# Six low weight halves of the odd layer's input projection, made by adding DMAs

## The chip, the cores and the metric

The kernel runs on one core of one Trainium2 chip. The metric is the device time of one execution in microseconds (us). The engines are TensorE (PE; its weight loads are PEld), VectorE (DVE), ScalarE (ACT), GpSimd (POOL) and SyncE (SP). Each runs its own instructions strictly in the order of the program and waits on semaphores for the others. Columns and waits of the profile name them by the short forms.

## The reference

A trunk of two layers over 512 tokens of width 1024, float32. Each layer applies a token mixer, cross-attention to 256 memory tokens and a squared-ReLU MLP, each followed by a layer norm with a scaled residual. The change lies in the mixer of the odd layer:

```python
p = h @ od_w_in[j]                                   # (512, 1024) @ (1024, 3600)
y_c = _conformer_conv(p[..., :o1], ...)              # sigmoid gate, causal conv of 31 taps, LayerNorm, SiLU
y_d = _mamba2_ssd(p[..., o1:o2], p[..., o2:o3], p[..., o3:], ...)   # conv of 4 taps, SSD in chunks of 128
mix = jnp.concatenate([y_c, y_d], axis=-1) @ od_w_out[j]
```

## The kernel before, in words

**Products in three parts.** A float32 product x @ w is made as hi*hi + lo*hi + hi*lo: each operand is split into a high half, which is its value rounded to TensorE's fp32r type, and a low half, which is the operand less its high half. The weights come as a stream of chunks of 128 x 1024 floats (512 KB). For each chunk SyncE loads the raw floats into one of three raw slots (`w_raw`, L546), ScalarE copies them into a high slot (`w_hi`, L1610, which counts up `w_hi_done`), VectorE subtracts the high from the raw into a low slot (`w_lo`, L2186, which counts up `w_split`), and TensorE multiplies. In this stage there are three high and three low slots, so chunk c can be split once chunk c-3 has been used (`chunk_done`). SyncE reloads a raw slot when `w_split` says that the low half of its last chunk is made.

**The odd layer's input projection** is the stage `in1`: 29 chunks, called chunk 0 to chunk 28 here, each giving one tile of 128 features x 512 tokens in a PSUM bank. For each chunk TensorE (`feature_major`, product at L795) runs sixteen products with the high weights, then waits for the low half (L799), then runs eight products with it. Chunks 0 to 7 are the conformer's gates and values in turn, 8 the step sizes, 9 to 20 the inputs of the short convolution, 21 to 28 the output gate. Between some chunks TensorE does small work of the mixer: before 15 the transposes of the step sizes, before 20 to 23 eight transposes each.

**ScalarE's loop over the chunks.** Turn i first splits chunk i+2 (its high half, once chunk i-1 is done), then waits for chunk i to be done, takes its bank (a sigmoid, or for chunks 9 to 20 the first tap of the short convolution, `ssd_first`, L2006), then makes three products of the conformer's 31-tap convolution (`conf_product`, L1988 and L1992; from turn 3 on, products 3(i-3) to 3(i-3)+2), then for turns 10 to 21 the SiLU of the tile before (`ssd_gate`, L2023). Turn 8 also has the small chain of the step sizes, with its function table loads. A product goes to one of two buffers, and ScalarE waits until POOL has added the product before last.

**POOL's loop.** The conformer's 31 taps of a channel tile are shared: ScalarE makes 14 products per tile, of which the first goes straight to the sum, POOL adds the other 13 (L715) one by one and counts them in `added`, VectorE does the rest. There are four channel tiles, so 56 products and 52 additions.

**VectorE's loop** does the other taps, three steps of the short convolution per tile, and in each turn the low half of chunk i+2. A bank is given back to TensorE when the short convolution on it is finished.

Everything is in an order written out by hand; no planner moves instructions.

Of the kernel before, what the change touches and what calls it, by code (L numbers as in the profile page):

```python
# [16 lines left out]
ALU = mybir.AluOpType  # L17
# [52 lines left out]
FIRST = {}  # L70
_n = 0
# [51 lines left out]

LN_ORDER = [(0, 1, 2, 3), (0, 2, 1, 3), (0, 1, 2, 3)]


# [13 lines left out]
_n = 0  # L140
# [95 lines left out]
def build(nc, x_tok, x_feat, mem_feat, weights, vectors, lora, lru_w, ln_rows, out):  # L236
    with ExitStack() as ctx:
# [256 lines left out]
        def bank(stg, i):  # L494
            return ps[BANK[stg, i]]

        def of(stg, suffix, n):


            return S(FAMILY[stg] + suffix), BEFORE[stg] + n  # L500
# [29 lines left out]
        @block.sync  # L530
        def _(sp):
            sp.dma_start(stage[:, 0:2], x_feat[:, 0:2]).then_inc(part_in[0], 16)
            sp.dma_start(w_raw[:, 0], weights[0]).then_inc(landed[0], 16)
            for i in range(1, 4):
                sp.dma_start(stage[:, 2 * i:2 * i + 2], x_feat[:, 2 * i:2 * i + 2]).then_inc(part_in[i], 16)
            sp.dma_start(w_raw[:, 1], weights[1]).then_inc(landed[1], 16)
            sp.dma_start(vec[:], vectors).then_inc(S("vec_in"), 16)
            sp.dma_start(lora_sb[:], lora).then_inc(S("const_in"), 16)
            sp.dma_start(lru_sb[:], lru_w).then_inc(S("const_in"), 16)
            ln_at = {FIRST["out0"] + 6: 0, FIRST["up0_0"] + 2: 1, FIRST["out1"] + 4: 2,  # L540
                     FIRST["out1"] + 9: 3, FIRST["up1_0"] + 2: 4}
            blocks_at = {FIRST[f"up{l}_{q}"] + 2: QUARTERS * l + q for l in range(2) for q in range(QUARTERS)}
            for c in PLAIN[2:]:
                if RAW_PREV[c] is not None:
                    sp.wait_ge(S("w_split"), RAW_PREV[c] + 1)
                sp.dma_start(w_raw[:, RAW[c]], weights[SOURCE[c]]).then_inc(landed[RAW[c]], 16)  # L546
                if c in blocks_at:
                    d = blocks_at[c]
                    l, q = divmod(d, QUARTERS)
                    if q == 0:  # L550
                        sp.wait_ge(S("pv_mm"), 8 * (l + 1))
                    for name in FREED_BY:
                        if q:
                            sp.wait_ge(S("w_split"), FIRST[f"down{l}_{q - 1}"] + FREED_BY[name] + 2)
                        n = B_BLOCK[name]
                        two = weights[DOWN_SOURCE[d] + n:DOWN_SOURCE[d] + n + 2].rearrange("c p w -> p c w")
                        sp.dma_start(b_raw[:, n:n + 2], two).then_inc(part_in[n // 2], 16)
                if c == FIRST["out0"] + 5:
                    sp.wait_ge(S("ro_mm"), 2)
                    sp.dma_start(h[:], x_tok).then_inc(S("h_moved"), 16)  # L560
                if c in ln_at:
                    n = ln_at[c]
                    if n == 0:
                        sp.wait_ge(S("mix_done"), 1)
                    if n:
                        sp.wait_ge(S("h_ready"), NT * n)
                    sp.dma_start(gb[:], ln_rows[n:n + 1].to_broadcast([P, 2, D])).then_inc(S("gb_in"), 16)
                if c == FIRST["in1"] + 8:
                    sp.wait_ge(*of("lnt0_2", "_mm", KD))
                    sp.dma_start(spill, h[:]).then_inc(S("h_moved"), 16)  # L570
                if c == FIRST["out1"] + 2:
                    sp.wait_ge(S("h_moved"), 32)
                    sp.wait_ge(*made("sy", 8))
                    sp.dma_start(h[:], spill).then_inc(S("h_moved"), 16)
            sp.wait_ge(S("w_split"), FIRST["up1_3"] + 8)
            sp.dma_start(last_rows[:], ln_rows[5:6].to_broadcast([P, 2, D])).then_inc(S("gb_in"), 16)
            for t in range(NT - 1):
                sp.wait_ge(S("rows_shifted"), t + 1)
                sp.dma_start(out[:, t], h[:, t]).then_inc(S("stored"), 16)
            for half in range(2):  # L580
                part = slice(half * HALF, half * HALF + HALF)
                sp.wait_ge(S("out_rows"), half + 1)
                sp.dma_start(out[:, NT - 1, part], h[:, NT - 1, part]).then_inc(S("stored"), 16)
            sp.wait_ge(S("stored"), 16 * (NT + 1))
# [3 lines left out]
        def _(pool):  # L588
# [60 lines left out]
            pool.memset(small[:, 250:251], GN_EPS).then_inc(S("masks"), 1)  # L649

            def r_times_k(b):
                pool.wait_ge(S("r_k"), b + 1)
                pool.tensor_tensor(BON[b][:], p0[:, 2 * b:2 * b + 2, PAD:PW], p0[:, 4 + 2 * b:6 + 2 * b, PAD:PW],
                                   ALU.mult).then_inc(S("r_rk"), 1)
# [52 lines left out]
            for j in range(4):  # L707
# [4 lines left out]
                for n in range(1, POOL_TAPS):  # L712
# [3 lines left out]
                        .then_inc(S("pool_add"), 1)  # L716
                    pool.wait_ge(S("pool_add"), added)
            pool.wait_ge(S("h_moved"), 32)
            pool.wait_ge(S("s_dtee"), 1)
            for n in range(6):  # L720
# [50 lines left out]
        def _(pe):  # L771
# [12 lines left out]
            def feature_major(stg, count, xhi, xlo, n, ready_hi=None, ready_lo=None, first_alone=False, last_tile=None,  # L784
# [12 lines left out]
                def low_weights(i):  # L797

                    pe.wait_ge(S("w_split"), c0 + i + 1)  # L799
                    for k in range(KD):  # L800
# [12 lines left out]
                if first_alone:  # L813

                    begin(0)
                    for m in range(KD // 2):
# [7 lines left out]
                        if m == 0:  # L824
                            pe.wait_ge(S("w_split"), c0 + 1)
                        for k in two:
# [3 lines left out]
                elif ready_hi:  # L830

                    begin(0)
                    for k in range(KD + 1):
                        if k < KD:
                            pe.wait_ge(*ready_hi(k))
                            product(0, k, hi_slot, xhi, first=k == 0)
                            if k == 0:
                                pe.wait_ge(S("w_split"), c0 + 1)
                            product(0, k, lo_slot, xhi)
# [18 lines left out]
            def token_major(stg, tiles, kts, xhi, xlo, ready=None, between=None, by_token=False, slot=range(12)):  # L858
# [3 lines left out]
                for half in range(2):  # L862
# [10 lines left out]
                    for i in range(n_half - together):  # L873
                        pe.wait_ge(S("w_hi_done"), c0 + i + 1)
                        for k in (2 * i, 2 * i + 1):
# [4 lines left out]
                            for t in range(tiles):  # L880
                                product(k, t, xhi, hi_slot, first=k == 0)
                                product(k, t, xlo, hi_slot)
                        pe.wait_ge(S("w_split"), c0 + i + 1)
                        for k in (2 * i, 2 * i + 1):
# [5 lines left out]
                    for t in range(tiles):  # L890
# [5 lines left out]
                        if t == 0:  # L896
                            pe.wait_ge(S("w_split"), c0 + n_half)
                        for k in range(kts - 2 * together, kts):
# [371 lines left out]
            def dt_tokens():  # L1270

                pe.wait_ge(S("s_acum"), 1)
                for m in range(2):
# [203 lines left out]
            def seven_products(l, q):  # L1477

                stg, d = f"down{l}_{q}", QUARTERS * l + q
                for j, (_, _, pair, after) in enumerate(PRODUCTS):  # L1480
# [15 lines left out]
                    if q == QUARTERS - 1 and j >= 5:  # L1496
# [4 lines left out]
                        for t in range(2):  # L1501
# [3 lines left out]
                            if t == 0:  # L1505
                                pe.wait_ge(S("w_split"), c0 + 2)
                            for k in range(4):
# [6 lines left out]
                    for m in range(2):  # L1514
# [9 lines left out]
                        for k in two:  # L1524
                            for t in range(2):
                                product(k, t, x_low, hi_slot)
                        pe.wait_ge(S("w_split"), c0 + m + 1)
                        for t in range(2):
# [46 lines left out]
        def _(act):  # L1575
# [17 lines left out]
            def split(upto):  # L1593

                while n_split[0] < min(upto, N_CHUNKS):
# [12 lines left out]
                    if c in FIRST_IN_ROWS:  # L1608
                        act.wait_ge(S("h_ready"), NT * (3 * FIRST_IN_ROWS[c] + 2))
                    act.activation(hi_slot(c), raw_chunk(c), ACT.Copy).then_inc(S("w_hi_done"), 1)  # L1610
                    n_split[0] += 1

# [412 lines left out]
            for i in range(29):  # L2025
# [26 lines left out]
                if i == 12:  # L2052
                    act.wait_ge(S("s_acum"), 1)
                    done(act.activation(sums_hi[:], sdt[:, 1], ACT.Copy), "s_sums")
                if i == 22:
                    act.wait_ge(S("s_alo"), 1)
                    step(act.activation(to_sums[0:16], sums_hi[:].bitcast(F32), ACT.Copy))
# [8 lines left out]
                if i == 22:  # L2066
                    act.wait_ge(S("s_dte"), 1)
                    step(act.activation(stm[:, 2], stm[:, 2], ACT.Exp))
                    step(act.activation(stm[:, 3], stm[:, 3], ACT.Exp))
                    done(act.activation(small[:, GROWTH:GROWTH + 64], stm[:, 1].rearrange("p c h -> p (c h)"), ACT.Exp),  # L2070
                         "s_dtee")
                if i == 23:
# [85 lines left out]
        def _(dve):  # L2158
# [22 lines left out]
            def split(upto):  # L2181

                while n_split[0] < min(upto, N_CHUNKS):
                    c = n_split[0]
                    dve.wait_ge(S("w_hi_done"), c + 1)
                    dve.tensor_tensor(lo_slot(c), raw_chunk(c), f(hi_slot(c)), ALU.subtract).then_inc(S("w_split"), 1)  # L2186
                    n_split[0] += 1

# [653 lines left out]
            for i in range(29):  # L2842
# [17 lines left out]
                if i == 10:  # L2860
# [5 lines left out]
                    step(dve.tensor_scalar(raw, sdt[:, 0], small[0:16, 200:201], -1.0, MUL, MUL))  # L2866
                    done(dve.tensor_tensor_scan(sdt[:, 1], m_scan[0:16], raw, 0.0, MUL, ADD), "s_acum")
                if i == 15:
# [4 lines left out]
                if i == 16:  # L2873
                    dve.wait_ge(S("masks"), 4)
                    dve.wait_ge(S("s_sums"), 2)
                    done(tt(to_sums[32:48], sdt[:, 1], f(sums_hi[:]), SUB), "s_alo")
                if i == 18:

                    dve.wait_ge(S("slast_out"), 1)
                    done(tt(stm[:, 2], stm[:, 3], stm[:, 1], SUB), "s_dte")  # L2880
                if i == 26:
# [178 lines left out]
```

## Time and profile before

| | |
|---|---|
| median of 3 runs | 1594.85 us (1594.43 to 1595.13) |
| profiled execution | 1593.46 us, span 1591.5 us |
| busy, TensorE / VectorE / ScalarE / GpSimd | 98 / 74 / 53 / 12% of the span |
| stage `in1` | about 795 to 980 us of the span |

The span runs from the first to the last instruction; the execution's own time is a little longer. A timeline row gives the start, the time from the start of the first to the end of the last of the merged instructions, engine, line, operation and count, and in brackets how long the engine had been idle and who released it. Matmuls are pipelined: one row of 0.39 us starts every 0.227 us.

### The profile page before, as it was taken

The numbers are of one execution on the slowest core, as the hardware profiler recorded it, in microseconds if no ns is written. First come the engines' busy times: TensorE is split into PE (matmuls) and PEld (weight loads), VectorE is DVE, ScalarE is ACT, GpSimd is POOL, SyncE is SP. The second block draws the span as 40 slices with busy tenths as digits, with TensorE's granted clock in tenths as the row PEclk, the third lists the DMA queues.
The fourth block names the chain that finished last, engine by engine and source line by source line (L and its number), as shares of the span: only waits on it lengthen the run. The fifth ranks groups of instructions, "written<-read, shape, count | busy, mean of one in ns | idle before, by whom it ended". The sixth has DMA issues, their size and how long they took to land.

```text
span 1591.5 us, 24434 instructions
## 1 busy us (share of the span) xinstructions
PE 1562.0 (98%) x9706; PEld 1299.1 (82%) x9706; DVE 1171.7 (74%) x1364; ACT 845.0 (53%) x1090; POOL 184.4 (12%) x184
## 2 busy tenths in 40 slices
PE   9999999999999999999999999999999999999996
PEld 8878898988878888888778877789888788888885
DVE  4469767764789868686979976787557897776768
ACT  5645644464355554554568866535552654545454
POOL 6001201001100000000026743100020000000002
PEclk9999999999999999999999999999999999999998
DMA  6222004442161505050042320344421615050401
GB/s 216 80 80 68 16 4 154 147 149 68 54 218 48 198 14 187 25 185 27 1 159 80 105 82 14 133 159 136 156 59 59 235 47 184 27 182 21 155 27 53
DMA packets 40784, 159.57 MB, mean 100 GB/s; under 512 B 4064, under 2 KB 4192, under 8 KB 39264
## 3 DMA queue, kind: packets, MB, share of 16 engines
q1 hardware_dynamic: 40384, 155.93, 29.1%
q10 hardware_dynamic: 288, 2.10, 0.4%
q8 instruction: 77, 1.26, 0.3%
q14 instruction: 35, 0.29, 0.1%
HBM read 153.81 MB, written 4.19 MB: 99 GB/s over the span
## 4 chain that ended last, share of the span: by engine, by line
PE 84%; DVE 8%; ACT 4%; issue 2%; POOL 2%; POOLq 0%; ACTq 0%; DVEq 0%
PE bank L795 42%; PE bank L1491 18%; PE bank L869 14%; DVE act_lo L2199 1%; PE bank L1029 1%; POOL cacc L715 1%; PE bank L1014 1%; DVE mix L2199 1%; ACT cprod L1992 1%; ACT sconv L2006 1%; PE bank L1109 0%; PE bank L1397 0%; DVE mts L2199 0%; PE bank L1044 0%; PE bank L780 0%
## 5 line engine op out<-in xcount | busy, mean ns | idle before, releaser
L795 PE MATMUL bank<-act_hi,w_hi 128*128 128x512 f32 x792 | 311.3, 394 | 2.1 <-DVE sconv L2202 1.9
L795 PE MATMUL bank<-act_lo,w_hi 128*128 128x512 f32 x792 | 307.6, 390 | 0.9 <-DVE act_lo L2199 0.9
L2186 DVE TENSOR_TENSOR w_lo<-w_raw,w_hi 128x1024 fp32r<-128x1024 f32 x167 | 211.7, 1272 | 121.2 <-ACT w_hi L1610 117.9
L1610 ACT ACTIVATE w_hi<-w_raw 128x1024 fp32r<-128x1024 f32 x167 | 176.6, 1061 | 115.4 <-PE bank L869 76.9
L795 PE MATMUL bank<-act_hi,w_lo 128*128 128x512 f32 x792 | 199.8, 389 | 0.1
L795 PEld LDWEIGHTS bank<-act_hi,w_hi 128*128 128x128 f32 x792 | 148.6, 188 | 35.8 <-issue 2.5
L795 PEld LDWEIGHTS bank<-act_lo,w_hi 128*128 128x128 f32 x792 | 148.7, 188 | 33.8 <-DVE act_lo L2199 2.3
L795 PEld LDWEIGHTS bank<-act_hi,w_lo 128*128 128x128 f32 x792 | 148.6, 188 | 31.5 <-DVE w_lo L2186 0.8
L1943 ACT ACTIVATE bank<-bank 128x512 f32<-128x512 f32 x64 | 37.2, 582 | 169.7 <-PE bank L795 169.6
L715 POOL TENSOR_TENSOR cacc<-cacc,cprod 128x512 f32<-128x512 f32 x52 | 71.9, 1383 | 451.4 <-ACT cprod L1992 448.9
L869 PE MATMUL bank<-w_hi,act_hi 128*128 128x512 f32 x288 | 112.8, 392 | 1.5 <-DVE act_lo L2199 1.5
L869 PE MATMUL bank<-w_hi,act_lo 128*128 128x512 f32 x288 | 112.2, 389 | 0.0
L1934 ACT ACTIVATE a_hi<-a_raw 128x1024 fp32r<-128x1024 f32 x46 | 48.8, 1062 | 60.7 <-PE bank L1491 60.5
L795 PE MATMUL bank<-act_lo,x_hi 128*128 128x512 f32 x192 | 74.9, 392 | 1.1 <-DVE act_lo L2199 1.1
L795 PE MATMUL bank<-act_hi,x_hi 128*128 128x512 f32 x192 | 75.3, 392 | 0.4 <-ACT act_hi L1847 0.3
L869 PE MATMUL bank<-w_lo,act_hi 128*128 128x512 f32 x288 | 74.7, 389 | 0.0
L2199 DVE TENSOR_TENSOR h<-h,bank 128x512 f32<-128x512 f32 x96 | 65.8, 685 | 2.2 <-PE bank L1491 0.2
L869 PEld LDWEIGHTS bank<-w_hi,act_hi 128*128 128x128 f32 x288 | 54.1, 188 | 13.4 <-issue 1.9
L2186 DVE TENSOR_TENSOR w_lo<-b_raw,w_hi 128x1024 fp32r<-128x1024 f32 x42 | 51.1, 1224 | 18.8 <-ACT w_hi L1610 18.1
L1491 PE MATMUL bank<-w_hi,a_hi 128*128 128x512 f32 x232 | 64.0, 389 | 0.0
L1491 PE MATMUL bank<-w_hi,a_lo 128*128 128x512 f32 x232 | 64.0, 389 | 0.0
L869 PEld LDWEIGHTS bank<-w_lo,act_hi 128*128 128x128 f32 x288 | 54.0, 188 | 11.3
(402 smaller groups left out, 3169.5 us busy)
## 6 DMA issues: line engine op xcount, KB each, us to landing
w_raw<-weights SPq DMA_DIRECT2D x199, 512.0 KB, 3.5
b_raw<-weights SPq DMA_DIRECT2D x32, 1024.0 KB, 5.0
gb<-ln_rows SPq DMA_DIRECT2D x5, 1024.0 KB, 11.4
stage<-x_feat SPq DMA_DIRECT2D x4, 512.0 KB, 6.2
h<-x_tok SPq DMA_DIRECT2D x1, 2048.0 KB, 7.8
stage<-mem_feat ACTq DMA_DIRECT2D x2, 1024.0 KB, 7.8
spill<-h SPq DMA_DIRECT2D x1, 2048.0 KB, 8.7
h<-spill SPq DMA_DIRECT2D x1, 2048.0 KB, 7.7
```

The costliest lines, as they stand in the source:

```text
L715: pool.tensor_tensor(cacc2[:, j % 2], cacc2[:, j % 2], cprod[:, added % 2], ALU.add)\
L795: return pe.matmul(banks[i][:, 0:n], w(c0 + i)[:, k * P:k * P + P], x[:, k, 0:n], start=first, stop=last)
L869: return pe.matmul(o[t][:, 0:HALF], x[:, slot[k], t * P:t * P + P], w(c0 + k // 2)[:, kk * HALF:kk * HALF + HALF], start=first, stop=last)
L1014: last = each(lambda c, q, tok, feat, cf, ct: pe.matmul(compact(o, j, c, q, n), M_[b][tok, j, ct], halves(NBH[b][tok, j, ct], n, True), st ...
L1029: last = each(lambda c, q, tok, feat, cf, ct: pe.matmul(compact(o, j, c, q, n), left[tok, j, ct], halves(right[tok, j, ct], n, v < 5), sta ...
L1491: return pe.matmul(o[t][:], a[:, k, t * P:t * P + P], w(c0 + k // 2)[:, k % 2 * HALF:k % 2 * HALF + HALF], start=(after is None and k == 0 ...
L1610: act.activation(hi_slot(c), raw_chunk(c), ACT.Copy).then_inc(S("w_hi_done"), 1)
L1934: done(act.activation(operand_at(n)[0], A_OPERAND[name], ACT.Copy), "x_hi")
L1943: step(act.activation(o[:], o[:], ACT.Relu))
L1992: done(act.activation(cprod[:, added % 2], src, ACT.Copy, scale=V("ccw", 4 * k + j)), "c_prod")
L2186: dve.tensor_tensor(lo_slot(c), raw_chunk(c), f(hi_slot(c)), ALU.subtract).then_inc(S("w_split"), 1)
L2199: return dve.tensor_tensor(o, a, b_, op)
```

## The change

Six of the 29 chunks, 7, 10, 13, 16, 19 and 22, get their low half in another way. Behind the copy into the high slot ScalarE writes the negated high half into the low slot (the same rounding with a scale of -1, counted in `w_neg`). GpSimd then issues a DMA that reads the chunk's raw weights from memory a second time and adds them onto the low slot, which gives raw less high. TensorE waits for that DMA's semaphore (`lo_in`, two in turn) where it waited for VectorE, and VectorE leaves these chunks out. SyncE may reload the raw slot of such a chunk as soon as the negation has read it. GpSimd issues the DMA for chunk c right after its tap addition number 3(c-5). Some semaphores of the SSD part are merged into shared ones with the same waits (`s_acum`, `s_alo` and `s_dte` into `s_steps`, `s_dtee` into `s_sums`).

```diff
+SUMMED = [FIRST["in1"] + _i for _i in (7, 10, 13, 16, 19, 22)]
+SUM_NTH = {_c: _n for _n, _c in enumerate(SUMMED)}
...
+        lo_in = [S(f"lo_in{i}") for i in range(2)]
+        def low_ready(c):
+            if c in SUM_NTH:
+                return lo_in[SUM_NTH[c] % 2], 16 * (SUM_NTH[c] // 2 + 1)
+            return S("w_split"), c + 1 - sum(n <= c for n in SUMMED)
+        def raw_read(c):
+            return (S("w_neg"), SUM_NTH[c] + 1) if c in SUM_NTH else low_ready(c)
...
-                    sp.wait_ge(S("w_split"), RAW_PREV[c] + 1)
+                    sp.wait_ge(*raw_read(RAW_PREV[c]))
...
+            def low_sum(c):
+                n = SUM_NTH[c]
+                pool.wait_ge(S("w_neg"), n + 1)
+                if n >= 2:
+                    pool.wait_ge(lo_in[n % 2], 16 * (n // 2))
+                pool.dma_start(lo_slot(c), weights[SOURCE[c]], accum_op=ALU.add).then_inc(lo_in[n % 2], 16)
...
                     pool.wait_ge(S("pool_add"), added)
+                    for c in SUMMED:
+                        if added == 3 * (c - FIRST["in1"] - 5):
+                            low_sum(c)
             pool.wait_ge(S("h_moved"), 32)
-            pool.wait_ge(S("s_dtee"), 1)
+            pool.wait_ge(S("s_sums"), 4)
...
-                    pe.wait_ge(S("w_split"), c0 + i + 1)
+                    pe.wait_ge(*low_ready(c0 + i))
...
                     act.activation(hi_slot(c), raw_chunk(c), ACT.Copy).then_inc(S("w_hi_done"), 1)
+                    if c in SUM_NTH:
+                        act.activation(lo_slot(c), raw_chunk(c), ACT.Copy, scale=-1.0).then_inc(S("w_neg"), 1)
...
                 while n_split[0] < min(upto, N_CHUNKS):
                     c = n_split[0]
+                    n_split[0] += 1
+                    if c in SUM_NTH:
+                        continue
                     dve.wait_ge(S("w_hi_done"), c + 1)
                     dve.tensor_tensor(lo_slot(c), raw_chunk(c), f(hi_slot(c)), ALU.subtract).then_inc(S("w_split"), 1)
-                    n_split[0] += 1
```

The other places that waited for `w_split` use `low_ready` in the same manner, and `raw_read` at the end of the stream.

## Rows read from the trace of the kernel before

**Rows 1.** the page's busy table: busy us (share of the span) xinstructions
```profile
PE 1562.0 (98%) x9706; PEld 1299.1 (82%) x9706; DVE 1171.7 (74%) x1364; ACT 845.0 (53%) x1090; POOL 184.4 (12%) x184
```

**Rows 2.** waits, 795 to 1000 us, TensorE: who <- releaser: us, times, longest
```profile
PE bank L795 <- DVE sconv L2202: 1.9, 2, 1.3
PE bank L795 <- DVE act_lo L2199: 0.9, 2, 0.6
PE bank L1321 <- ACT cbt L2081: 0.5, 1, 0.5
```

**Rows 3.** groups by shape, 806 to 975 us: count | busy, mean ns | idle
```profile
L2186 DVE TENSOR_TENSOR w_lo<-w_raw,w_hi 128x1024 fp32r<-128x1024 f32 x29 | 42.0, 1450 | 24.8 <-ACT w_hi L1610 24.0
...
L1610 ACT ACTIVATE w_hi<-w_raw 128x1024 fp32r<-128x1024 f32 x28 | 29.7, 1061 | 1.0
```

**Rows 4.** timeline, TensorE: start, us, operation [idle before <-releaser]
```profile
838.56 1.98 PE L795 MATMUL bank<-act_hi,w_lo 128*128 128x512 f32 x8
...
854.88 1.98 PE L795 MATMUL bank<-act_hi,w_lo 128*128 128x512 f32 x8
...
871.33 2.11 PE L795 MATMUL bank<-act_hi,w_lo 128*128 128x512 f32 x8
...
876.90 1.98 PE L795 MATMUL bank<-act_hi,w_lo 128*128 128x512 f32 x8
...
888.62 1.98 PE L795 MATMUL bank<-act_hi,w_lo 128*128 128x512 f32 x8
...
928.51 1.03 PE L1292 MATMUL bank<-ident,p 128*128 128x128 f32 x8
...
933.03 1.98 PE L795 MATMUL bank<-act_hi,w_lo 128*128 128x512 f32 x8
...
1577.38 1.07 PE L1491 MATMUL bank<-x_lo,end_hi 128*128 128x512 f32 x4
```

**Rows 5.** timeline, ScalarE, 825 to 875 us
```profile
827.89 1.07 ACT L1610 ACTIVATE w_hi<-w_raw 128x1024 fp32r<-128x1024 f32 x1
829.69 0.78 ACT L1999 ACTIVATE bank<-cu,vec 128x512 f32<-128x512 f32 x1 [0.73 <-PE bank L795]
...
846.01 0.68 ACT L2031 ACTIVATE p<-bank,vec 16x512 f32<-16x512 f32 x1 [1.29 <-PE bank L795]
...
867.20 0.76 ACT L2006 ACTIVATE sconv<-bank,vec 128x512 f32<-128x512 f32 x1
867.99 1.48 ACT L1992 ACTIVATE cprod<-cu,vec 128x512 f32<-128x512 f32 x2
...
872.63 0.76 ACT L2006 ACTIVATE sconv<-bank,vec 128x512 f32<-128x512 f32 x1
```

**Rows 6.** timeline, POOL, the same stretch
```profile
831.37 4.05 POOL L715 TENSOR_TENSOR cacc<-cacc,cprod 128x512 f32<-128x512 f32 x3 [1.58 <-ACT cprod L1992]
...
847.59 4.05 POOL L715 TENSOR_TENSOR cacc<-cacc,cprod 128x512 f32<-128x512 f32 x3 [2.66 <-ACT cprod L1992]
...
868.85 4.94 POOL L715 TENSOR_TENSOR cacc<-cacc,cprod 128x512 f32<-128x512 f32 x3 [2.28 <-ACT cprod L1992]
```

**Rows 7.** DMA, 795 to 960 us: packets, MB, share; issues, KB, us to landing
```profile
q1 hardware_dynamic: 4320, 17.30, 31.5%
...
w_raw<-weights SPq DMA_DIRECT2D x29, 512.0 KB, 3.4
```

**Rows 8.** DMA issues over the whole run: KB each, us to landing
```profile
b_raw<-weights SPq DMA_DIRECT2D x32, 1024.0 KB, 5.0
gb<-ln_rows SPq DMA_DIRECT2D x5, 1024.0 KB, 11.4
stage<-x_feat SPq DMA_DIRECT2D x4, 512.0 KB, 6.2
```

**Rows 9.** stretches after the last product: busy by engine, PEclk, DMA share
```profile
1582.00:1583.00 1.00, 0.00 (x0) 0.00 (x0) 0.93 (x3) 0.68 (x1) 1.00 (x2) 1.00 0.00 0
1583.00:1584.00 1.00, 0.00 (x0) 0.00 (x0) 0.93 (x3) 0.29 (x1) 1.00 (x1) 0.54 0.72 291
```

More of the change, by code:

```diff
@@ L553, in _ @@
                         if q:
-                            sp.wait_ge(S("w_split"), FIRST[f"down{l}_{q - 1}"] + FREED_BY[name] + 2)
+                            sp.wait_ge(*low_ready(FIRST[f"down{l}_{q - 1}"] + FREED_BY[name] + 1))
                         n = B_BLOCK[name]
@@ L574, in _ @@
                     sp.dma_start(h[:], spill).then_inc(S("h_moved"), 16)
-            sp.wait_ge(S("w_split"), FIRST["up1_3"] + 8)
+            for i in range(5, 8):
+                sp.wait_ge(*raw_read(FIRST["up1_3"] + i))
             sp.dma_start(last_rows[:], ln_rows[5:6].to_broadcast([P, 2, D])).then_inc(S("gb_in"), 16)
@@ L824, in feature_major @@
                         if m == 0:
-                            pe.wait_ge(S("w_split"), c0 + 1)
+                            pe.wait_ge(*low_ready(c0))
                         for k in two:
@@ L837, in feature_major @@
                             if k == 0:
-                                pe.wait_ge(S("w_split"), c0 + 1)
+                                pe.wait_ge(*low_ready(c0))
                             product(0, k, lo_slot, xhi)
@@ L882, in token_major @@
                                 product(k, t, xlo, hi_slot)
-                        pe.wait_ge(S("w_split"), c0 + i + 1)
+                        pe.wait_ge(*low_ready(c0 + i))
                         for k in (2 * i, 2 * i + 1):
@@ L896, in token_major @@
                         if t == 0:
-                            pe.wait_ge(S("w_split"), c0 + n_half)
+                            pe.wait_ge(*low_ready(c0 + n_half - 1))
                         for k in range(kts - 2 * together, kts):
@@ L1270, in dt_tokens @@
             def dt_tokens():
-                pe.wait_ge(S("s_acum"), 1)
+                pe.wait_ge(S("s_steps"), 1)
                 for m in range(2):
@@ L1505, in seven_products @@
                             if t == 0:
-                                pe.wait_ge(S("w_split"), c0 + 2)
+                                pe.wait_ge(*low_ready(c0 + 1))
                             for k in range(4):
@@ L1526, in seven_products @@
                                 product(k, t, x_low, hi_slot)
-                        pe.wait_ge(S("w_split"), c0 + m + 1)
+                        pe.wait_ge(*low_ready(c0 + m))
                         for t in range(2):
@@ L2052, in _ @@
                 if i == 12:
-                    act.wait_ge(S("s_acum"), 1)
+                    act.wait_ge(S("s_steps"), 1)
                     done(act.activation(sums_hi[:], sdt[:, 1], ACT.Copy), "s_sums")
                 if i == 22:
-                    act.wait_ge(S("s_alo"), 1)
+                    act.wait_ge(S("s_steps"), 2)
                     step(act.activation(to_sums[0:16], sums_hi[:].bitcast(F32), ACT.Copy))
@@ L2066, in _ @@
                 if i == 22:
-                    act.wait_ge(S("s_dte"), 1)
+                    act.wait_ge(S("s_steps"), 3)
                     step(act.activation(stm[:, 2], stm[:, 2], ACT.Exp))
@@ L2070, in _ @@
                     done(act.activation(small[:, GROWTH:GROWTH + 64], stm[:, 1].rearrange("p c h -> p (c h)"), ACT.Exp),
-                         "s_dtee")
+                         "s_sums")
                 if i == 23:
@@ L2866, in _ @@
                     step(dve.tensor_scalar(raw, sdt[:, 0], small[0:16, 200:201], -1.0, MUL, MUL))
-                    done(dve.tensor_tensor_scan(sdt[:, 1], m_scan[0:16], raw, 0.0, MUL, ADD), "s_acum")
+                    done(dve.tensor_tensor_scan(sdt[:, 1], m_scan[0:16], raw, 0.0, MUL, ADD), "s_steps")
                 if i == 15:
@@ L2875, in _ @@
                     dve.wait_ge(S("s_sums"), 2)
-                    done(tt(to_sums[32:48], sdt[:, 1], f(sums_hi[:]), SUB), "s_alo")
+                    done(tt(to_sums[32:48], sdt[:, 1], f(sums_hi[:]), SUB), "s_steps")
                 if i == 18:
                     dve.wait_ge(S("slast_out"), 1)
-                    done(tt(stm[:, 2], stm[:, 3], stm[:, 1], SUB), "s_dte")
+                    done(tt(stm[:, 2], stm[:, 3], stm[:, 1], SUB), "s_steps")
                 if i == 26:
```

## The prediction

> **What bounds the kernel now.** First the page's table of busy shares: TensorE is busy 98% of the span, VectorE 74%, ScalarE 53% [rows 1]. So an edit that only unloads VectorE can win no more than TensorE still waits for. Next, the odd layer's input projection, by the table of waits in its stretch: the matrix rows wait 1.9 us in all for VectorE's convolution (a bank freed late) and 0.5 us for ScalarE [rows 2]; a low half from VectorE is not in that list. The lows cost TensorE next to nothing today.
>
> The timeline of TensorE gives the rhythm. The eight low products of chunk 7 start at 838.56, those of chunk 10 at 854.88 [rows 4]: three chunks in 16.32, so 5.44 us per chunk of 24 products, 0.227 us each, 3.63 us for the sixteen high ones and 1.81 us for the eight low ones. TensorE's order is fixed: if a low half is late, it stands still.
>
> ScalarE's timeline shows the second thing to see. Chunk 5's lows start two chunks before chunk 7's, at 827.68, and end 1.81 later at 829.49; ScalarE, idle till then, begins its work on that chunk at 829.69, 0.2 us later. Chunk 11 ends at 854.88 + 5.44 + 1.81 = 862.13, and ScalarE comes to it at 867.20: now it lags by 5.1 us [rows 4, 5]. From there ScalarE runs row on row, one turn of its loop (convolution start, three tap products, gate, next chunk's high half) taking the 5.43 us from 867.20 to 872.63 [rows 5]. It can't win the lag back. POOL's tap additions follow ScalarE's products [rows 6].
>
> **The change part by part.**
>
> *Taken from VectorE.* Six subtractions of 1.45 us, 8.7 us in all [rows 3]. They lay beside matmuls. What comes back is at most the 1.9 us of bank waits.
>
> *Added to ScalarE.* Six negations with the operand shapes of the high half's copy, so 1.06 us each [rows 3]. Chunk 7's stands between that copy and an idle 0.73 us, and delays ScalarE by 0.3 us; chunk 10's is hidden in an idle 1.29 us [rows 5]. The other four fall into the stretch without idle time and delay what follows there, the taps that release the sum first of all.
>
> *Added to POOL.* Six adding DMAs, each issued after a count of tap additions: 6, 15, 24, 33, 42, 51. The count runs 13 to a channel tile, ScalarE's products 14 (the first is a copy), so these are products 6, 16, 25, 35, 45 and 54, and turn i of ScalarE's loop makes products 3(i-3) to 3(i-3)+2 after chunk i is done. So the sum for chunk 7 is released in turn 5 (first product), 10 in turn 8 (second), 13 in turn 11 (second), 16 in turn 14 (third), but 19 in turn 18 and 22 in turn 21 (first): for these two the chunk just ahead must already be finished.
>
> *The price of one sum, from issue to landing.* No DMA of POOL's is in this trace, so I bound it by other queues. The weight loads of 512 KB land in 3.4 us in this stretch [rows 7]. A sum reads its destination too, 1 MB read in all; a 1 MB load takes 5.0 us, the 512 KB loads that share the engines with others at the start took 6.2, and the slowest, 1 MB of broadcast rows, 11.4 [rows 8]. I take 6.2: the size is that of the row, and here too a weight load per chunk runs beside it. Ends: 3.4 and 11.4. Below 3.4 I see no reason, as it moves no less than the plain load.
>
> Now each sum: the room is the time from its issue to TensorE's first low product, the stall is 6.2 less the room. One tap addition is 4.05 / 3 = 1.35 us.
> - Chunk 7: the first of three additions from 831.37 ends at 832.72 [rows 6]; with 0.3 for the negation 833.0. Needed at 838.56. Room 5.5, stall 0.7.
> - Chunk 10: the second addition from 847.59 ends at 850.29, needed at 854.88 [rows 4, 6]. Room 4.6, stall 1.6.
> - Chunk 13: the second of three additions that take 4.94 from 868.85 ends at 872.14 [rows 6]; with the negation 1.06 and the 0.7 by which chunk 7's stall shifts ScalarE, 873.9. Needed at 871.33 [rows 4], shifted by the 2.3 of both stalls: 873.6. Room -0.3, stall 6.5. That pause lets ScalarE catch up, and most of its lag is gone.
> - Chunk 16: from chunk 14's end: negation 1.0, the 0.2 seen above, convolution start 0.79, product 0.73 and 0.13 to POOL [rows 5, 6], three additions 4.05: 6.9 us. Chunk 14 ended at 876.90 + 1.81 = 878.71, chunk 16's lows start at 888.62 [rows 4]: 9.9. Room 3.0, stall 3.2.
> - Chunk 19: from chunk 18's end 0.2 + 0.79 + 0.73 + 0.13 + 1.35 = 3.2; needed 3.63 after it. Room 0.4, stall 5.8.
> - Chunk 22: the same 3.2 from chunk 21's end; needed after eight transposes and sixteen products, which for chunk 23 take from 928.51 to 933.03 [rows 4], 4.5. Room 1.3, stall 4.9.
>
> Stalls: 0.7 + 1.6 + 6.5 + 3.2 + 5.8 + 4.9 = 22.7 us. Less 1.9 for the bank waits, which a ScalarE without lag ends: 20.8.
>
> *The clock.* TensorE's last product ends at 1577.38 + 1.07 = 1578.45; the granted clock is 1.00 up to 1583 and 0.54 in the next microsecond [rows 4, 9], so it fell to 1.2 GHz some 4.6 us after the work stopped. Three stalls are longer than that. Each could cost nothing or, if the low level lasts as long as the pause, half of 4.6 = 2.3 us; I take 1 us for the two longest: 2.
>
> *The rest.* POOL's wait for the fourth step of a shared count ends at the same instruction as before; the raw slot of a summed chunk comes free after the negation. ScalarE waits for no weight load here, so both are nothing; if 3 MB more of reading slows the loads, they have a chunk (5.4 us) of cover. POOL's time to issue delays only its own next addition, inside the taken price.
>
> **Sum.** 20.8 + 2 = 22.8 us on the profiled execution's 1593.46 (span 1591.5, and 2.0 around it): 1616.3. The median of the runs is 1.4 above that execution: 1617.7.
>
> **The rivals.**
>
> *A quick sum.* Landing in 3.4 us like a plain load [rows 7]. Then chunks 7 and 10 are in time; chunk 13 has a room of 871.33 - 873.20 = -1.9 and stalls 5.3; 16 stalls 0.9 (a rest of the lag stays), 19 stalls 3.0, 22 stalls 2.1: 11.3 less 1.9, 9.4 us, 1604.3. For it: the DMA engines are 31.5% busy in this stretch [rows 7]. Against: two reads for one write, and POOL must make the descriptors. Trainium skill, "DMA: Bandwidth & Descriptors", section on the anatomy of a DMA on the GpSimd path: about 2.0 us and the bytes at 436 GB/s, an estimate of 3.2 us for 512 KB, measured for copies. By that this rival would be the forecast; no row here shows a GpSimd transfer.
>
> *A slow sum.* 8 to 11.4 us. At 11.4 [rows 8] the stalls are 5.9, 6.8, 7.9 (no lag is left), 8.4, 11.0 and 10.1, 50.1 us less 1.9, and with all six long enough for the clock some 8 more: 1651. For it: POOL is slowed by its neighbours, three additions take 4.94 where others take 4.05 [rows 6], and making descriptors may suffer likewise. Against: that factor on 6.2 us makes 7.6, not 8 and more, and the DMA engines have time. Trainium skill, "SBUF — State Buffer", the box on VectorE blocking DMA: GpSimd can't write descriptors while VectorE runs in a mode that takes both ports. By that rule the sums would land as late as this rival says wherever such instructions lie; no row here shows a descriptor written.
>
> *Not slower.* VectorE's 8.7 us of relief ends the bank waits and the sums arrive unseen: 1594.85 - 1.9 = 1593.0. It is decided at chunk 19: the sum must land within 0.4 us of its issue, where the plain load takes 3.4 [rows 7], or be issued three additions earlier than I count.
>
> *Stalls given back.* Work later in the layer waits less because ScalarE, VectorE and POOL had time. The waits of TensorE in the whole stretch of 205 us sum to 3.3 [rows 2], 1.9 of it already counted; so at most 1.4.
>
> **How the numbers follow.** Landing 5 to 8 us: 0.60. At 5 the stalls are 0, 0.4, 6.5, 2.0, 4.6 and 3.7, with 1 for the clock less 1.9: 16.3, or 1611; at 8 they are 2.5, 3.4, 6.5, 5.0, 7.6 and 6.7, with 4 less 1.9: 33.8, or 1629. Quick: 0.20. Slow: 0.15. Not slower: 0.05, of it 0.03 faster. 0.2% is 3.2 us, about what a measurement of this kernel can tell from no change. Forecast 1618; range 1604 to 1642, from the quick end up to a landing near 9.5 us; faster 0.03, same 0.02, slower 0.95.
>
> **What would show it.** Right: matrix rows that wait for an adding DMA at the lows of chunks 13, 16, 19 and 22, longest at 13 and 19, short or none at 7 and 10; POOL's issues for 19 and 22 after the last low product of 18 and 21; ScalarE's lag behind TensorE gone after chunk 13; no bank wait for VectorE. Wrong: a wait at 19 under 2 us (the price of a sum, or my count of products), no stall at 13 (ScalarE's lag), or a clock that stays at 2.4 GHz through stalls of 6 us.

## The result and the profile after

The changed kernel takes 1620.31 us, the median of 5 runs (1619.94 to 1621.32), beside 1594.85 us for the kernel before in runs taken with them: a ratio of 1.0163, with a 95% interval of 1.0152 to 1.0174, or 25.5 us. The prediction was 1618.0. The profiled execution took 1621.32 us, its span 1619.6.

The busy table answers to [rows 1]. VectorE lost six instructions and 6.1 us, ScalarE and POOL gained six each; but TensorE, with the same 9706 products, is busy 10.6 us longer: its products have become slower.

```profile
PE 1572.6 (97%) x9706; PEld 1305.4 (81%) x9706; DVE 1165.6 (72%) x1358; ACT 851.4 (53%) x1096; POOL 187.5 (12%) x190
```

The waits of TensorE from 795 to 1000 us (who <- releaser: us, times, longest) answer to [rows 2]. VectorE's 1.9 us for the convolution are gone, as forecast, and 18.1 us for an adding DMA stand at the top.

```profile
PE bank L824 <- DMA w_lo<-weights: 18.1, 5, 5.4
PE bank L824 <- DVE act_lo L2232: 0.9, 2, 0.6
PE bank L1350 <- ACT cbt L2112: 0.5, 1, 0.5
```

The DMA view of the same stretch answers to [rows 7] (packets, MB, share of the 16 engines; below, KB each and us to landing). The plain weight loads still land in 3.4 us; the sums, on POOL's queue q0, in 5.5 (5.2 to 5.7).

```profile
q0 software_dynamic: 864, 3.15, 9.3%
...
w_raw<-weights SPq DMA_DIRECT2D x29, 512.0 KB, 3.4
w_lo<-weights POOLq DMA_DIRECT2D x6, 512.0 KB, 5.5
```

TensorE's timeline (start, us, operation, [idle before <- releaser]) answers to [rows 4]: chunks 7, 10, 12 to 14, 16 to 20 (15 is left out), and 21 to 23.

```profile
841.22 2.12 PE L824 MATMUL bank<-act_hi,w_lo 128*128 128x512 f32 x8
...
858.93 2.11 PE L824 MATMUL bank<-act_hi,w_lo 128*128 128x512 f32 x8 [1.08 <-DMA w_lo<-weights]
...
869.94 1.98 PE L824 MATMUL bank<-act_hi,w_lo 128*128 128x512 f32 x8
880.99 3.78 PE L824 MATMUL bank<-act_hi,w_lo 128*128 128x512 f32 x8 [5.45 <-DMA w_lo<-weights]
888.89 1.97 PE L824 MATMUL bank<-act_hi,w_lo 128*128 128x512 f32 x8
...
902.98 3.68 PE L824 MATMUL bank<-act_hi,w_lo 128*128 128x512 f32 x8 [2.23 <-DMA w_lo<-weights]
910.17 1.98 PE L824 MATMUL bank<-act_hi,w_lo 128*128 128x512 f32 x8
915.88 1.98 PE L824 MATMUL bank<-act_hi,w_lo 128*128 128x512 f32 x8
...
926.61 3.78 PE L824 MATMUL bank<-act_hi,w_lo 128*128 128x512 f32 x8 [5.12 <-DMA w_lo<-weights]
934.80 1.98 PE L824 MATMUL bank<-act_hi,w_lo 128*128 128x512 f32 x8
941.15 1.98 PE L824 MATMUL bank<-act_hi,w_lo 128*128 128x512 f32 x8
951.87 3.78 PE L824 MATMUL bank<-act_hi,w_lo 128*128 128x512 f32 x8 [4.22 <-DMA w_lo<-weights]
961.03 1.98 PE L824 MATMUL bank<-act_hi,w_lo 128*128 128x512 f32 x8
```

Two things are to be seen here. First the pauses themselves: from chunk 12 to 13 it is 11.05 us where 5.44 is normal, so 5.61 are lost, and in the same way 0.2 at chunk 7, 1.2 at 10, 2.4 at 16, 5.3 at 19 and 4.4 at 22: 19.1 us. Then the lows that follow a pause take 3.7 to 3.8 us where 1.98 or 2.11 is normal, and the way to the next chunk is too long as well: 7.90 us from 13 to 14 where the kernel before takes 5.57 [rows 4]. Against the spacing of undisturbed chunks (5.44 us, 6.35 behind 19 and 22 with their transposes) the four long pauses lose 2.5, 1.7, 1.8 and 2.8 us in this second way, 8.9 in all. Against these stands what the bank waits no longer cost: 1.9 us by the table, 2.4 by the spacing, as chunks 20 to 23 took 21.47 us in the kernel before (from the row below to 933.03 [rows 4]), where three undisturbed spacings of 6.35 make 19.05. So 19.1 + 8.9 - 2.4 = 25.6 us. The timeline itself says 25.3 from chunk 7's lows to chunk 23's, 119.81 us after and 94.47 before [rows 4], and the medians say 25.5.

```profile
911.56 1.98 PE L795 MATMUL bank<-act_hi,w_lo 128*128 128x512 f32 x8
```

The stretches around the pause of chunk 13 give the reason (us; busy of PE, PEld, DVE, ACT, POOL; granted clock; DMA share; GB/s). They answer to [rows 9].

```profile
878.50:879.00 0.50, 0.00 (x0) 0.00 (x0) 0.50 (x2) 0.47 (x2) 0.50 (x1) 1.00 1.04 205
879.00:879.50 0.50, 0.00 (x0) 0.00 (x0) 0.50 (x1) 0.47 (x2) 0.50 (x1) 0.60 1.07 213
879.50:880.00 0.50, 0.00 (x0) 0.00 (x0) 0.46 (x2) 0.50 (x1) 0.50 (x1) 0.50 1.11 221
885.50:886.00 0.50, 0.50 (x3) 0.40 (x2) 0.31 (x1) 0.47 (x2) 0.00 (x0) 0.58 1.04 426
886.00:886.50 0.50, 0.50 (x4) 0.40 (x3) 0.47 (x2) 0.47 (x2) 0.01 (x1) 1.00 0.52 205
```

TensorE stops near 875.5. The clock falls to 1.2 GHz near 879.2 and comes back to 2.4 GHz near 885.9, 4.9 us after work began again at 880.99. Those 4.9 us of work at half speed cost 2.45. In the same half-microsecond stretches the granted clock stays at 0.50 for 3.4, 3.7 and 5.7 us of the work behind the pauses of 16, 19 and 22; half of all four is 8.9 us, the loss that the spacing shows.

### The profile page after: what moved, and what is told of

Same layout as the page of the kernel before. It is cut to its first block, busy times and chain, and to the rows that moved or that the text cites. A ratio compares the mean times of both kernels' runs of the same rounds, so it can differ in the third digit from the quotient of the medians.

```text
span 1619.6 us, 24440 instructions
## 1 busy us (share of the span) xinstructions
PE 1572.6 (97%) x9706; PEld 1305.4 (81%) x9706; DVE 1165.6 (72%) x1358; ACT 851.4 (53%) x1096; POOL 187.5 (12%) x190
## 4 chain that ended last, share of the span: by engine, by line
PE 83%; DVE 7%; ACT 4%; issue 2%; DMA 2%; POOL 1%; POOLq 0%; SPq 0%; DVEq 0%; ACTq 0%
PE bank L824 42%; PE bank L1520 18%; PE bank L898 14%; DMA w_lo<-weights 1%; DVE act_lo L2232 1%; PE bank L1058 1%; PE bank L1043 1%; POOL cacc L741 1%; DVE mix L2232 1%; ACT cprod L2023 1%; PE bank L1138 0%; PE bank L1426 0%; ACT sconv L2037 0%; DVE mts L2232 0%; PE bank L809 0%
## 5 line engine op out<-in xcount | busy, mean ns | idle before, releaser
L2220 DVE TENSOR_TENSOR w_lo<-w_raw,w_hi 128x1024 fp32r<-128x1024 f32 x161 | 206.0, 1284 | 132.9 <-ACT w_hi L1639 130.1
L824 PE MATMUL bank<-act_hi,w_lo 128*128 128x512 f32 x792 | 207.1, 400 | 18.2 <-DMA w_lo<-weights 18.1
L824 PEld LDWEIGHTS bank<-act_hi,w_lo 128*128 128x128 f32 x792 | 152.4, 193 | 52.8 <-DMA w_lo<-weights 20.6
```

The lines of the kernel that those rows point to most:

```text
L824: return pe.matmul(banks[i][:, 0:n], w(c0 + i)[:, k * P:k * P + P], x[:, k, 0:n], start=first, stop=last)
```

## The experiments

Three questions: is it the place of the issue that stops TensorE, or ScalarE's added work alone; where do the 8.9 us after the pauses come from; and what sets the price of a sum?

**Negations alone.** ScalarE negates as in the change, but VectorE makes the six low halves as before, after the negations.

```
-SUMMED = [FIRST["in1"] + _i for _i in (7, 10, 13, 16, 19, 22)]
+NEGATED = [FIRST["in1"] + _i for _i in (7, 10, 13, 16, 19, 22)]
+SUMMED = []
...
-                    if c in SUM_NTH:
+                    if c in NEGATED:
...
+                    if c in NEGATED:
+                        dve.wait_ge(S("w_neg"), NEGATED.index(c) + 1)
```

> ScalarE makes the six negations, but VectorE makes all low halves again by subtracting, after the negation, into the same slot; GpSimd issues no DMA. Theory (ScalarE has no idle time from chunk 9 to 22, so a row added there reaches TensorE): the negations of chunks 7 and 10 are hidden, that of 13 costs what exceeds a slack of some 0.3 us (0.65), those of 16, 19 and 22 about 0.95 each, so 3.5 us: about 1598 us. Rival (the negations are hidden and the whole loss is late sums and the clock): 1594.9 us.

Measured: 1597.4 us beside 1594.75 of before, ratio 1.0015 (1.0006 to 1.0023). The waits, 795 to 1000 us:

```profile
PE bank L825 <- DVE sconv L2238: 3.7, 2, 2.4
...
PE bank L825 <- DVE w_lo L2223: 0.8, 1, 0.8
```

ScalarE's extra work is worth 2.7 us when nothing else is late: the bank waits for the convolution, whose first pass is ScalarE's, grow from 1.9 to 3.7, and one low half is late by 0.8. What goes beyond that, up to 25.5, needs the DMAs.

**Sums issued early.** The same six sums, each issued by POOL right after its negation and not 1, 2, 2, 3, 3 and 4 additions later, as in the change.

```
+EARLY = {_c: 3 * (_c - FIRST["in1"] - 5) - 1 for _c in SUMMED}
+EARLY = {_c: _p - (_p % POOL_TAPS == 0) for _c, _p in EARLY.items()}
...
-                        if added == 3 * (c - FIRST["in1"] - 5):
+                        if POOL_TAPS * j + n == EARLY[c]:
```

> All six sums as in the changed kernel, but each issued as soon as its negation is made, ahead of the three tap additions of that turn (for 19 and 22 six ahead). Theory (the loss is the place of the issue): landing 0.3 + 5.5 us after the negation is in time for 7, 10 and 22, late by about 2.6 us for 13 (ScalarE's lag) and under 1 us for 16 and 19; the clock stays at 2.4 GHz; 1597 to 1600 us. Rival (an adding DMA costs by itself, through its traffic, its issue on GpSimd or the slot it holds): still over 1610 us.

Measured: 1599.59 us, ratio 1.003 (1.0019 to 1.0041). Of the 25.5 us 20.7 are gone, so the place of the issue, not the sum as such, is what the change pays for. One wait is left, at chunk 13, and one fall of the clock. The table of waits, and then the landing of the sums in the tile view:

```profile
PE bank L826 <- DMA w_lo<-weights: 4.9, 1, 4.9
```

```profile
DMA to landing us min/median/max: 6.4/7.6/9.0
```

The wait is larger than the 2.6 us worked out for it, because these sums land 2 us later than those of the change. The sum for chunk 13 is issued at 868.97; SyncE's reload of the raw slot that the negation has just let go is issued at 868.46. The negation releases both, and both read 512 KB at once; each of the six sums has such a reload, issued 0.5 to 0.6 us ahead of it.

**Early, and the reload held.** To test that reading: the early sums again, but the raw slot is reloaded only when its sum has landed (the edit against the early version).

```
-            return (S("w_neg"), SUM_NTH[c] + 1) if c in SUM_NTH else low_ready(c)
+            return low_ready(c)
```

> The early issue again, but SyncE reloads the raw slot of a summed chunk only when the sum has landed, not as soon as the negation has read it. Theory (in the early kernel negation releases both the sum and the next raw load, they share the DMA engines, and the sums took 7.6 us in the median and 9.0 for chunk 13): the sums land in 5.5 to 6 us, the wait at chunk 13 falls from 4.9 to about 2.8 us, the clock holds, 1596 to 1597 us. Rival (a sum takes longer there because VectorE or GpSimd's own additions hold up its issue): landing and time stay as in the early kernel, 1599.6 us.

(The 9.0 us were chunk 16's sum; chunk 13's took 7.5, which with 5.5 in its place gives the 2.8 us too.)

Measured: 1596.15 us beside 1594.05, ratio 1.0014 (1.0005 to 1.0023). Waits and landing again:

```profile
PE bank L826 <- DMA w_lo<-weights: 3.1, 2, 2.8
```

```profile
DMA to landing us min/median/max: 5.4/5.5/5.6
```

The landing is back at 5.5, so the reload was what stretched it. The wait at chunk 13 falls to 2.8 us, and after this one the lows take 2.11 us, at the full clock. It is the best version with all six sums, and still no gain: the bank waits of the kernel before, 1.9 us, were all there was to win, and chunk 13's sum costs more than that.

**No idle array.** Products of a zero block are put into the four long pauses, added to the bank that is open; the sums stay where the change has them.

```
+FILL = {FIRST["in1"] + _i: _n for _i, _n in ((13, 5), (16, 2), (19, 5), (22, 4))}
...
+                    for _ in range(FILL.get(c0 + i, 0)):
+                        pe.matmul(banks[i][0:64, :], bdones[0:64, 64:128], xhi[0:64, 0].bitcast(F32), start=False, stop=False)
```

> The changed kernel, with products of a zero block added ahead of the wait for the sums of chunks 13, 16, 19 and 22 (5, 2, 5 and 4 of about 0.86 us, less than each wait), into the same bank, so that TensorE works where it stood still. Theory (8.9 us of the loss is TensorE at 1.2 GHz after each pause): the granted clock stays at 1.00, the eight low products take 1.98 us again and not 3.78, the sums land when they did: about 1612 us. Rival (the products behind a pause are slow for another reason, or the next pause grows by what the clock gives back): 1620 us.

Measured: 1614.47 us, ratio 1.012 (1.0106 to 1.0134), 5.8 us less than the changed kernel. TensorE's timeline at chunk 13, and the clock of two stretches that had it at 0.91 and 0.50 in the changed kernel:

```profile
874.57 4.50 PE L830 MATMUL bank<-act_hi,bdones 64*64 64x512 f32 x10
880.38 2.11 PE L825 MATMUL bank<-act_hi,w_lo 128*128 128x512 f32 x8 [1.31 <-DMA w_lo<-weights]
...
885.96 1.98 PE L825 MATMUL bank<-act_hi,w_lo 128*128 128x512 f32 x8
```

```profile
875.00:880.00 5.00, 4.07 (x10) 1.06 (x8) 4.30 (x4) 4.81 (x8) 4.66 (x5) 1.00 0.77 142
880.00:885.00 5.00, 4.62 (x20) 3.85 (x21) 4.59 (x7) 3.10 (x4) 2.20 (x3) 1.00 0.43 146
```

The sum lands as late as before, but now 5.58 us lead from chunk 13 to 14, not 7.90, and likewise 5.59, 6.51 and 6.48 after the other three: 8.3 of the 8.9 us come back. The rest, some 0.15 us a pause, is about what lows of 2.11 us are longer than those of 1.98. The rival has a small part in it: the pauses grew by some 1.3 us, most of it at chunk 16, which comes 8.72 us after 15 where it was 7.83. So from chunk 7's lows to chunk 23's 6.9 us are won; the medians differ by 5.8, and what makes the other 1.1 stays open. It is the clock, then, that made the products behind a pause slow. The Trainium skill, "TensorE: Matmul & The Clock Gate", section on HAM oscillation, tells of such a case: waits for a DMA between groups of products let the clock fall again and again, and it stays up where a group's work is much longer than the wait. The trace agrees with the first: granted 0.50 at each of the four pauses. Longer groups no run here tries; what the filler shows is that the clock stays at 1.00 when the pauses are filled.

**Two sums only.** Chunks 7 and 10 alone.

```
-SUMMED = [FIRST["in1"] + _i for _i in (7, 10, 13, 16, 19, 22)]
+SUMMED = [FIRST["in1"] + _i for _i in (7, 10)]
```

> Only chunks 7 and 10 are summed, the other 27 by VectorE. Theory (loss by late sums): the waits that the changed kernel shows for these two, 0.15 and 1.1 us, and no clock loss: about 1596 us, and the 2.4 us that the changed kernel's profile lost in layer 0 have nothing to do with the sums. Rival (adding DMAs anywhere cost a fixed price, such as those 2.4 us ahead of the stage): 1598 us or more.

Measured: 1594.62 us, ratio 0.9998 (0.9989 to 1.0006). TensorE's waits:

```profile
PE bank L824 <- DMA w_lo<-weights: 1.0, 1, 1.0
...
PE bank L824 <- DVE sconv L2235: 0.5, 1, 0.5
```

Chunk 7's sum costs no wait that the table lists (0.2 us by the spacing), chunk 10's 1.0 us, and the wait for the convolution falls from 1.9 to 0.5: cost and gain cancel. So the two sums that the prediction held cheap are cheap, and the 25.5 us come with the other four. The merged semaphores are in this version too, so they cost nothing that can be seen.

**One late sum.** Only chunk 19's.

```
+SUMMED = [FIRST["in1"] + _i for _i in (19,)]
```

> Only chunk 19 is summed, at its place in the changed kernel; 28 by VectorE. Theory (ScalarE's lag is part of the stall, and in the changed kernel the pause at chunk 13 had paid it off for those behind): with no earlier pause the issue comes 5.1 us of lag and 0.9 of negation later, the wait at 19 is about 10 us instead of 5.1, the clock costs 2.4, the bank waits of 1.9 go: about 1605 us. Rival (each late sum costs a fixed amount, for 19 its 5.1 and 1.8 of clock): 1600 us.

Measured: 1608.03 us beside 1594.05, ratio 1.0088 (1.0074 to 1.0101): one sum costs 14 us, more than half of what six cost. TensorE's timeline, and POOL's:

```profile
919.12 3.78 PE L824 MATMUL bank<-act_hi,w_lo 128*128 128x512 f32 x8 [14.29 <-DMA w_lo<-weights]
927.47 1.98 PE L824 MATMUL bank<-act_hi,w_lo 128*128 128x512 f32 x8
```

```profile
907.82 1.26 POOL L741 TENSOR_TENSOR cacc<-cacc,cprod 128x512 f32<-128x512 f32 x1 [1.55 <-ACT cprod L2023]
912.14 1.05 POOL L675 DMA_DIRECT2D w_lo<-weights  x1 [3.05 <-issue]
```

TensorE runs dry at 904.8. ScalarE, which has not been let catch up by an earlier pause, makes the product that the release counts only at 906.96; POOL has added it at 909.08. So far the lag costs 4.2 us; I had 10 us for the wait and it became 14.3. Two terms were not foreseen: POOL's issue begins 3.05 us after the addition, where in the changed kernel it was 0.30 to 0.32 each time, and the sum lands in 6.9 us, beside a raw load issued 0.9 us after it, which itself takes 6.3 us. What POOL does in the 3.05 us stays open: the profile shows nothing that it waits for, and two packets of an instruction queue fall into them. That it is the run's first adding DMA does not explain it alone: in the changed kernel the first one follows its addition by 0.32 us.

**Copies in place of sums.** The same DMAs without the addition.

```
-                pool.dma_start(lo_slot(c), weights[SOURCE[c]], accum_op=ALU.add).then_inc(lo_in[n % 2], 16)
+                pool.dma_start(lo_slot(c), weights[SOURCE[c]]).then_inc(lo_in[n % 2], 16)
```

> The six DMAs at their places copy instead of add: the low slots then hold the raw weights, so the low products are computed from other numbers, and the work and order are otherwise those of the changed kernel. Theory (the add is what a sum costs over a plain load, reading its destination too): landing about 4 us instead of 5.5, each of the four late waits 1.5 us shorter, about 1613 us. Rival (it is GpSimd's way of issuing that is slow): landing 5.5 us, 1620 us.

Measured: 1612.26 us in its one run, beside 1594.05. The DMA queue, the landing in the tile view, and the wait:

```profile
q0 software_dynamic: 864, 3.15, 5.2%
```

```profile
DMA to landing us min/median/max: 3.7/3.9/4.4
```

```profile
PE bank L824 <- DMA w_lo<-weights: 12.7, 3, 5.3
```

Same packets, same bytes, but 5.2% of the engines' time and not 9.3%: the addition makes a packet 1.8 times as long, and the landing 5.5 us and not 3.9. The Trainium skill, "DMA: Bandwidth & Descriptors", section on the anatomy of a DMA on the GpSimd path, gives 2.0 us and the bytes at 436 GB/s, an estimate of 3.2 us. Here the measurement decides: copies took 3.7 to 4.4 us, some 0.5 to 1.2 more than that, and sums 5.2 to 5.7, 2.0 to 2.5 more. With 1.6 us less per transfer, the table lists no wait for chunks 10 and 16 any more (0.3 at 16 by the spacing), but 13 still waits 5.29 and 19 still 4.83 us: without those earlier pauses ScalarE keeps more of its lag and releases later (it comes to chunk 18 0.96 us after TensorE is done, in the changed kernel 0.37; chunk 19's copy is issued 0.6 us after its lows were due, the sum in the changed kernel just as they were due).

## Why the prediction came out as it did

The mechanism was the right one, and the room of each sum (issue to first low product) came out nearly as worked out from the rows of before. "Room" and "wait" in us, the wait from the spacing of the lows:

| chunk | room predicted | measured | wait predicted | measured |
|---|---|---|---|---|
| 7 | 5.5 | 5.5 | 0.7 | 0.2 |
| 10 | 4.6 | 4.3 | 1.6 | 1.2 |
| 13 | -0.3 | -0.2 | 6.5 | 5.6 |
| 16 | 3.0 | 3.4 | 3.2 | 2.4 |
| 19 | 0.4 | 0.0 | 5.8 | 5.3 |
| 22 | 1.3 | 1.2 | 4.9 | 4.4 |

The 0.3 and 0.4 us that are missing at 10 and 19 are for the most part the 0.30 us from POOL's addition to its issue, which the prediction left out.

- *The landing of a sum* was taken as 6.2 us by its nearest row, a 512 KB load that shares the engines [rows 8]; it was 5.5. This, against rooms 0.3 us smaller in sum, makes the waits 19.1 us and not 22.7. The two runs with a reload beside the sum show that 6.2 was not a wrong idea, only not this case: there it was 6.4 to 9.0.
- *The release.* POOL's issues for 19 and 22 begin at 921.32 and 946.26, after the last low products of 18 and 21 (915.88 and 941.15 + 1.98), as the count of products said.
- *ScalarE's lag* was to end at chunk 13. It did: its next convolution start waits for TensorE, where before it ran row on row [rows 5].

```profile
884.81 0.78 ACT L2037 ACTIVATE sconv<-bank,vec 128x512 f32<-128x512 f32 x1 [2.96 <-PE bank L824]
```

- *The bank waits* of 1.9 us (2.4 by the spacing) ended, as forecast. VectorE's relief is not needed for it: with only chunk 19 taken from VectorE they are gone as well (chunks 20 to 23 take 19.03 us there). A pause in which ScalarE and VectorE catch up is enough there.
- *The clock* is the step that was mis-sized: 2 us were taken, "1 us for the two longest", and 8.9 were lost (8.3 by the run that filled the pauses). Two things were wrong in it. It was assumed from the end of the run, where the clock fell 4.6 us after the last product [rows 9], that a pause shorter than that is free; but the clock fell 3.6, 2.0 and 3.1 us into the pauses at 13, 19 and 22, and at chunk 16, whose pause was only 2.2 us, as work resumed. And between its two bounds for a pause, nothing and 2.3 us, it took 1 us, for two pauses; all four cost 1.7 to 2.8 us each, as the low level lasted 3.4 to 5.7 us into the work, at 16 and 22 longer than the pause itself.

The two errors, 3.6 too much in the waits and 6.9 too little in the clock, cancel in part, which is luck; with the 0.5 more that the bank waits gave, 2.8 us are left, and the total of 1617.7 was 2.6 short. "A quick sum" was the rival for which a landing of 3.4 us would give 1604.3; the copies, landing in 3.9, gave 1612.3. It too left out most of the clock (chunks 13, 19 and 22 lose 2.6, 2.3 and 1.8 us of spacing there), and it held chunk 19's lag to be gone after 13, which is so only with longer pauses. "A slow sum" wanted a landing of 8 us and more; the sums of the changed kernel took 5.2 to 5.7, with VectorE busy 4.30 of the 5.00 us from 875 to 880 us, where chunk 13's was under way. Only sums with a reload beside them came near it, up to 9.0, and the reload held back was enough to bring those to 5.4 to 5.6. "Not slower" had its point of decision right: at chunk 19 the sum would have had to land within 0.4 us of its issue or be issued earlier, and the early issue did take away 20.7 us.

Of the difference of the two profiled executions, 27.9 us, some 2.5 arose in layer 0, long before the first sum; the medians, 25.5 apart, and the 25.3 of the timeline don't hold it. It looks like a difference between executions and not like an effect of the change: the same short wait of TensorE in layer 0 ends at 254.9 us in the profile before and at 257.4 after, but in the seven experiments' profiles anywhere from 254.4 to 256.7, and the version with two sums, whose layer 0 is that of the changed kernel, takes as long as the kernel before.

## What to carry to other kernels

Work that is moved off a busy engine onto a DMA is priced by its room: count from the instruction that really releases the issue, on the engine that lags, to the first use, and compare that with the landing. A pause of the bounding TensorE costs more than its length: here the four long ones lost 17.7 us themselves and 8.3 more at the low clock, whether the pause was 2.2 or 5.5 us. Look first at how much wait the old kernel has left to win: with 1.9 us of it no version here could gain more than that, however well it was placed, and none came out measurably faster than the kernel before.

## What the runs showed of the hardware

- The granted clock fell to 1.2 GHz 3.6, 2.0 and 3.1 us into pauses (chunks 13, 19 and 22), and after a pause of 2.2 us as work resumed (chunk 16), but stayed at 2.4 GHz through one of 2.8 us (early sums, reload held). The length of the pause alone does not tell whether it falls.
- An adding DMA of 512 KB takes 1.8 times the engines' time of a copy (9.3% against 5.2% for the same packets) and lands in 5.2 to 5.7 us against 3.7 to 4.4; issued 0.5 to 0.6 us after a plain load it took 6.4 to 9.0.
- POOL is busy 0.87 to 1.06 us with the issue of a sum, and 0.57 to 0.78 with that of a copy; it stood 3.05 us before one issue for no reason that the profile shows.
